# The raw input of a first residual turned on VectorE and moved inside SBUF, in place of TensorE transposes

### What is the reference?

```python
def first_block(x, g_mix, w_in, ...):            # x: (1, 512, 1024)
    h = rms_norm(x, g_mix[l])
    u, gb, gc, q, k, v = jnp.split(h @ w_in[l], splits, axis=-1)
    y_conv = gb * short_conv(gc * u, conv_w[l])
    y_attn = dilated_mixture(norm(q), norm(k), v)
    mix = jnp.concatenate([rms_norm(y_conv, ...), rms_norm(y_attn, ...)], axis=-1)
    x = x + mix @ w_out[l]                       # the first residual
    h = rms_norm(x, g_ffn[l])
    x = x + (jax.nn.silu(h @ w_gate[l]) * (h @ w_up[l])) @ w_down[l]
    return x                                     # then a second, hybrid layer
```

### What was edited?

Four `transpose` instructions on VectorE, one for each 128 tokens, turn every 32 x 32 block of `x_tok` into `xturn`; sixteen DMAs started by GpSimd then move the blocks to their partitions in `xT`. The tokens within a row of `xT` lie in another order, which the first residual addition undoes by its access pattern. `raw_turn` takes the place of `raw_evac`, and the order of VectorE's work ahead of the first `mix` is another one. `xturn` shares its place with `L`, so that the first `head_max` waits for the moves. `wo1` becomes two buffers.

```diff
+        xturn = at("xturn", [P, 4, KD, TB, 32], F32, A0 + 90112)
...
+            pool.wait_ge(xtn, TB)
+            for a in range(4):
+                for b in range(4):
+                    pool.dma_start(xT[32 * a:32 * a + 32].rearrange("p k (b n) -> p k b n", b=4)[:, :, b, :],
+                                   xturn[32 * b:32 * b + 32, a].rearrange("p k t j -> p k (t j)")).then_inc(xmv, 16)
...
-            def x_raw(k, bank):
-                transposes(bank, [x_tok[:, t, k * P:(k + 1) * P] for t in range(TB)]).then_inc(xt_mm, 1)
...
-                pe.wait_ge(xt_done, KD)
...
             project(Slot(0), each=h1_done)
-            for k in range(3):
-                x_raw(k, PB[2 + k])
...
             project(Slot(1))
-            pe.wait_ge(xt_done, 1)
-            for k in range(3, 6):
-                x_raw(k, (PB[6], PB[7], PB[2])[k - 3])
             project(Slot(2))
-            pe.wait_ge(xt_done, 5)
-            for k in range(6, KD):
-                x_raw(k, PB[k])
             freed(pe, Slot(0, 2))
             head_sums(0, Slot(1))
...
-            def raw_evac(ks):
-                for k in ks:
-                    dve.wait_ge(xt_mm, k + 1)
-                    v.tensor_copy(xT[:, k, :], (PB[2], PB[3], PB[4], PB[6], PB[7], PB[2], PB[6], PB[7])[k][:]
-                                  ).then_inc(xt_done, 1)
+            def raw_turn(ts):
+                for t in ts:
+                    v.transpose(xturn[:, :, :, t, :].rearrange("p a k j -> p k a j"),
+                                x_tok[:, t, :].rearrange("p (k a i) -> p k a i", k=KD, a=4)).then_inc(xtn, 1)
+            def raw_block(d):
+                return xT[:, d, :].rearrange("p (b t j) -> p t b j", b=4, t=TB)
+            def in_turn(t):
+                return t[:].rearrange("p (t b j) -> p t b j", b=4, t=TB)
...
+                if first:
+                    dve.wait_ge(xmv, 16 * 16)
                 if last:
                     head_max(i, masks1, lambda: split_lo(gb.next()))
...
-            raw_evac(range(3))
+            raw_turn(range(2))
             split_lo(Slot(0, 0).next())
+            raw_turn(range(2, TB))
+            split_lo(Slot(0, 1).next())
             steps_of_time()
             angles()
-            raw_evac(range(3, 6))
-            split_lo(Slot(0, 1).next())
-            raw_evac(range(6, KD))
             split_lo(Slot(0, 2).next())
             mix(0, True, False)
...
-                mark(TT(wo1[:], oc[:], rc[:], MU))
+                mark(TT(wo1[d % 2][:], oc[:], rc[:], MU))
...
-                mark(TT(xT[:, d, :], xT[:, d, :], wo1[:], AD))
+                mark(TT(in_turn(wo1[d % 2]), raw_block(d), in_turn(wo1[d % 2]), AD))
...
-                TT(xT[:, d, :], xT[:, d, :], wo2[d % 2][:], AD).then_inc(x1_rdy, 1)
+                TT(xT[:, d, :], wo1[d % 2][:], wo2[d % 2][:], AD).then_inc(x1_rdy, 1)
```

More of the change, by code:

```diff
@@ L193, in program @@
         nt1, nt2 = at("nt1", [P, S], F32, A0 + 4096), at("nt2", [P, S], F32, A0 + 6144)
-        wo1, wo2 = at("wo1", [P, S], F32, A0 + 8192), tuple(at(f"wo2{j}", [P, S], F32, A0 + 10240 + 4096 * j) for j in range(2))
+        wo1 = tuple(at(f"wo1{j}", [P, S], F32, A0 + 8192 + 4096 * j) for j in range(2))
+        wo2 = tuple(at(f"wo2{j}", [P, S], F32, A0 + 10240 + 4096 * j) for j in range(2))
         tga, tgb = at("tga", [P, KD, S], F32, A0), at("tgb", [P, KD, S], F32, A0 + 16384)
@@ L271, in program @@
         pe_pre, vec_cp, init_v, init_p = (sem(n) for n in ("pe_pre", "vec_cp", "init_v", "init_p"))
-        r0d, xt_mm, xt_done, sqa_rdy, sqd_rdy, tok_ln, tok_rs, tok_nw, xna, xnd, xn_mm, h1h, h1_done, vec_rdy, s5_cv = (
-            sem(n) for n in ("r0d", "xt_mm", "xt_done", "sqa_rdy", "sqd_rdy", "tok_ln", "tok_rs", "tok_nw", "xna", "xnd",
+        r0d, xtn, xmv, sqa_rdy, sqd_rdy, tok_ln, tok_rs, tok_nw, xna, xnd, xn_mm, h1h, h1_done, vec_rdy, s5_cv = (
+            sem(n) for n in ("r0d", "xtn", "xmv", "sqa_rdy", "sqd_rdy", "tok_ln", "tok_rs", "tok_nw", "xna", "xnd",
                              "xn_mm", "h1h", "h1_done", "vec_rdy", "s5_cv"))
```

### What did one profiled run look like?

One profiled execution on the slowest core, in us unless ns is written; L12 is line 12 of the kernel. 1 busy time (PEld: TensorE's weight loads), 2 busy tenths in 40 slices (PEclk: granted clock), 3 DMA queues, 4 the chain that ended last, 5 costly groups with the idle time before them and its releaser, 6 DMA issues.

```text
span 998.2 us, 14115 instructions
## 1 busy us (share of the span) xinstructions
PE 975.0 (98%) x4648; PEld 785.0 (79%) x4648; DVE 679.7 (68%) x1218; ACT 414.3 (42%) x671; POOL 171.2 (17%) x298
## 2 busy tenths in 40 slices
PE   7999999999999999999999999999999999999997
PEld 6877776677888888888888886888888887667886
DVE  7576695797666666645426668498987866765756
ACT  5454544544333232332312126945553235652343
POOL 3001101100000000865000001735660000000000
PEclk9999999999999999999999999999999999999999
DMA  7237657352533333244232323323233333642322
GB/s 230 85 91 228 166 169 184 87 150 76 170 104 104 91 98 105 85 147 135 99 105 84 105 75 105 87 84 86 64 87 103 97 92 85 167 117 74 101 89 85
DMA packets 146228, 112.22 MB, mean 112 GB/s; under 512 B 5100, under 2 KB 136428, under 8 KB 146188
## 3 DMA queue, kind: packets, MB, share of 16 engines
q1 hardware_dynamic: 138768, 85.83, 29.0%
q0 software_dynamic: 7184, 25.84, 9.8%
q10 hardware_dynamic: 236, 0.06, 0.0%
HBM read 99.65 MB, written 4.20 MB: 104 GB/s over the span
## 4 chain that ended last, share of the span: by engine, by line
PE 85%; DMA 6%; DVE 5%; issue 2%; ACT 2%; POOL 0%; DVEq 0%; SPq 0%; POOLq 0%
PE bank L622 17%; PE bank L624 16%; PE bank L623 16%; PE bank L882 4%; PE bank L881 4%; PE bank L883 4%; DMA pTd<-turned 3%; PE bank L606 2%; PE bank L607 2%; PE bank L608 2%; DMA mraw<-in_w_mod_dram 2%; PE bank L656 2%; PE bank L789 1%; PE bank L791 1%; PE bank L790 1%
## 5 line engine op out<-in xcount | busy, mean ns | idle before, releaser
L622 PE MATMUL bank<-hH,wH 128*128 128x512 f32 x840 | 330.1, 393 | 3.2 <-DVE wL L1581 3.1
L624 PE MATMUL bank<-hH,wL 128*128 128x512 f32 x840 | 327.8, 390 | 0.0
L623 PE MATMUL bank<-hL,wH 128*128 128x512 f32 x840 | 327.5, 390 | 0.0
L1581 DVE TENSOR_TENSOR wL<-raw,wH 128x1024 fp32r<-128x1024 f32 x155 | 196.4, 1268 | 137.8 <-ACT wH L1132 137.0
L1132 ACT ACTIVATE wH<-raw 128x1024 fp32r<-128x1024 f32 x155 | 164.0, 1058 | 273.7 <-PE bank L624 134.1
L622 PEld LDWEIGHTS bank<-hH,wH 128*128 128x128 f32 x840 | 158.2, 188 | 42.4 <-issue 9.2
L624 PEld LDWEIGHTS bank<-hH,wL 128*128 128x128 f32 x840 | 158.0, 188 | 33.0
L623 PEld LDWEIGHTS bank<-hL,wH 128*128 128x128 f32 x840 | 158.2, 188 | 32.1
L883 PE MATMUL bank<-aH,wL 128*128 (+1 forms) x160 | 62.3, 389 | 0.0
L882 PE MATMUL bank<-aL,wH 128*128 (+1 forms) x160 | 62.2, 389 | 0.0
L881 PE MATMUL bank<-aH,wH 128*128 (+1 forms) x160 | 62.2, 389 | 0.0
(11 more groups left out here) (479 smaller groups left out, 1482.1 us busy)
## 6 DMA issues: line engine op xcount, KB each, us to landing
raw<-in_w_in_dram SPq DMA_DIRECT2D x61, 512.0 KB, 3.6
mraw<-in_w_mod_dram POOLq DMA_DIRECT2D x24, 512.0 KB, 4.8
raw<-in_w_gate_dram SPq DMA_DIRECT2D x22, 512.0 KB, 3.7
raw<-in_w_up_dram SPq DMA_DIRECT2D x22, 512.0 KB, 3.7
raw<-in_w_down_dram SPq DMA_DIRECT2D x22, 512.0 KB, 3.2
raw<-in_w_out_dram SPq DMA_DIRECT2D x16, 512.0 KB, 3.8
pTd<-turned POOLq DMA_DIRECT2D x24, 320.0 KB, 6.4
x_tok<-in_x_dram SPq DMA_DIRECT2D x4, 512.0 KB, 5.2
```

Of the source, the lines that this page charges most:

```text
L622: mm(o, a, hH[:, k, :], start=(k == 0), stop=False)
L623: mm(o, a, hL[:, k, :], start=False, stop=False)
L624: ins = mm(o, b, hH[:, k, :], start=False, stop=(k == KD - 1))
L1581: TT(wL[s.par][:], raw[s.par][:], wH[s.par][:].bitcast(F32), SU).then_inc(lo_done, 1)
```

### What were the times without the change?

| what | before |
|---|---|
| time, median of 3 runs | 1000.41 us (997.51 to 1000.66) |
| span of the profiled execution | 998.2 us |
| TensorE matmuls busy | 975.0 us (98%), 4648 instructions |
| TensorE weight loads busy | 785.0 us (79%) |
| VectorE busy | 679.7 us (68%), 1218 instructions |
| ScalarE busy | 414.3 us (42%) |
| GpSimd busy | 171.2 us (17%) |
| chain that ended last, by engine | PE 85%, DMA 6%, DVE 5%, issue 2%, ACT 2% |
| software DMA queue (started by GpSimd) | 7184 packets, 25.84 MB |

### Faster or slower?

New time over old: 1.0052, so slower.

With the change the kernel takes 1004.06 us (median of 16 runs, 1002.46 to 1005.73) where the kernel before takes 1000.34 us (median of 16 runs, 995.72 to 1003.90). The ratio is 1.0052, 95% interval [1.0038, 1.0065]: about half a per cent slower. The profiled execution spans 1001.3 us, beside 998.2 us before.

What follows compares the result with a forecast made beforehand. The prediction took TensorE to bound the kernel where the change acts, with VectorE's new order deciding. It added 3.3 us of delay and about 1.3 us for a slow TensorE to 1000.4, giving 1005.0 us, range 999 to 1010.

Steps and rivals of the forecast that it cites:

- the 32 transposes are 3.5 us of TensorE's path: TensorE, raw transposes of 1.31, 1.31 and 0.87 us: they stand in its chain, so about 3.5 us is removed.
- the new order on VectorE decides: VectorE: fourth block's low half, ahead of the arithmetic, waits for ScalarE's high half; arithmetic ends near 37.7 instead of 31.2 us.
- the path runs through the sine and the copy of v: ScalarE: sine waits for the arithmetic; behind it a 1.28 us table load and the copy, ending near 39.8 us.
- The size of the wait: TensorE, done with the third projection near 33 us, idles almost 7 us; everything behind is 3.3 us later.
- The slow TensorE behind the idle stretch: TensorE after the idle stretch may run slow again: about 2 us more, somewhat more likely than not.
- the sixteen moves need no time in the sum: Moves start near 28 us and should land before their first waiter near 58; no time put on them.
- The sum: Whole kernel: 1000.4 + 3.3 + about 1.3 gives 1005.0 us; slower by over 0.3% 0.60.
- The other way the forecast allowed: Angles do not hold ScalarE, 3.5 us of transposes simply saved: 997 us; faster by over 0.3% given 0.14.

### Why was the prediction right?

The forecast was 1005.0 us, slower, and 1004.06 us was measured, with the ratio 1.0052 [1.0038, 1.0065] to the kernel before. The main cause is the one it named: the change puts the fourth weight slot's low half ahead of the angle arithmetic on VectorE; ScalarE's sine waits for the angles, the copy of v (the third projection) stands behind the sine, and TensorE stood 7.45 us waiting for that copy's bank before its next work, the head sums, and then ran at the lower clock.

- That the 32 transposes are 3.5 us of TensorE's path: right. The third projection ended at 33.1 us instead of 35.6, and the last eight transposes, 0.87 us, were no longer there. With the sine moved behind the copy of v, and so almost without the wait, the kernel took 995.72 us, ratio 0.9968 [0.9958, 0.9978].
- That the new order on VectorE decides: right. Put back in one line (the arithmetic ahead of that low half) the change took 999.29 us, ratio 0.9997 [0.9976, 1.0019]. The order alone in the kernel before, with its transposes, took 1006.19 us, 1.0077 [1.0053, 1.0101], though there a second wait, for the copies of the raw input, added about 0.8 us to it (an estimate: the copy of v ended at 42.13 us, and with the 0.15 us that lay between it and the head sums in the changed kernel these would have begun at 42.28 us; they began at 43.09).
- That the path runs through the sine and the copy of v: right. With VectorE's late arithmetic left alone and only the sine moved behind the copy, TensorE waited 0.78 us instead of 7.45.
- The size of the wait, forecast as almost 7 us and the head sums 3.3 us late: a little low. The wait was 7.45 us and the head sums 4.2 us late, 0.2 us of it from before the change acts. The arithmetic took 6.6 us, not the 6.05 us of the trace before; its start, forecast at 31.7 us, came at 31.66. The head sums began 0.15 us behind the end of the copy, where the forecast had put nothing.
- The slow TensorE behind the idle stretch, forecast at 2 us if it came: it came, and was worth 1.5 us. The granted clock was 0.54 from 40.6 to 44.2 us; with TensorE kept busy through the same wait it stayed at 1.00, the products behind it took 0.50 and 0.40 us instead of 0.79 and 0.63, and the kernel took 1001.68 us, ratio 1.0030 [1.0018, 1.0043].
- That the sixteen moves need no time in the sum: right for moves that start at 27.7 us, as here. With the arithmetic moved ahead of the last two block transposes the moves started at 34.3 us, ScalarE waited 7.5 us for a weight load, and the kernel took 1001.14 us, ratio 1.0019 [1.0005, 1.0034]; the same without the moves took 995.65 us, ratio 0.9979 [0.9959, 0.9998], though there two other loads also went out 6 us sooner. The forecast had looked only at the moves' first waiter, not at the loads that share the DMA engines with them.
- The sum, forecast as 3.3 us and 1.3 us, 4.6 us together: the two traces show 4.0 us at the head sums and 1.5 us of clock, 5.5 us at 44 us, both without the 0.2 us of the start. The medians differ by 3.7 us, the ratio of 1.0052 is 5.2 us. The terms were a little small; that the time still came within 1 us of 1005.0 us is in part luck, since the kernel before varied by 8 us from run to run.

The other way the forecast allowed, 997 us with the angles not holding ScalarE, is what the kernel does once the sine is moved: 995.72 us, and the ratio of 0.9968 on the 1000.34 us of the kernel before gives 997.1 us.

### What carries over to other kernels?

When work is taken from the engine that sets the time, read the order on the other engines as it will be afterwards: a step that waits in a queue holds everything behind it, needed or not. Here a 1.2 us low half, waiting 3.08 us for its input, held 6.6 us of arithmetic that was ready, and through a sine on a third engine a copy that had nothing to do with either. Before such a change, write down for each instruction that is moved what it waits for and who, in program order, stands behind it, and for each new DMA burst not only its own waiter but also the loads that fall into the same stretch.

### What did the runs show of the hardware that was not expected?

A wait's length alone did not tell whether TensorE's clock fell. Behind 7.45 us idle the grant was 0.54 (of 2.4 GHz, so nearly all at 1.2 GHz); in the kernel before, a wait of 2.38 us near 170 us was followed by a stretch at 0.83 in the mean; with the arithmetic put back ahead of the fourth slot's low half, a wait of 2.99 us left it at 1.00.

VectorE's small arithmetic took longer while GpSimd issued DMAs, and only in some operations. In the kernel after, two kinds side by side, while GpSimd issues the sixteen moves (27.74 to 36.96 us) and then two modulation loads (to 38.06 us):

```profile
32.10 0.27 DVE L1672 TENSOR_SCALAR sp<-sp 128x16 f32<-128x16 f32 x1
...
32.61 0.18 DVE L1674 SCALAR_TENSOR_TENSOR sp<-sp 128x16 f32<-128x16 f32 x1
...
34.92 0.32 DVE L1681 TENSOR_SCALAR spi<-spi 128x16 int32<-128x16 int32 x1
...
37.20 0.32 DVE L1703 TENSOR_SCALAR sp<-sp 128x16 f32<-128x16 f32 x1
37.55 0.17 DVE L1704 TENSOR_TENSOR sp<-sp 128x16 f32<-128x16 f32 x1
```

Five of the twelve tensor-scalar operations there took 0.22 to 0.32 us instead of 0.17, and no two-input one did. That is the half microsecond by which the forecast of the arithmetic was short. With the arithmetic ahead of the moves all of them took 0.17 us and the whole 6.06 us; so they did in the kernel before with the fourth slot's low half moved ahead of the arithmetic, just as late, where GpSimd issues nothing in that stretch. The Trainium skill's page "SBUF — State Buffer" (section "Who interferes with whom") says that copies and tensor-scalar operations of VectorE can use a port pair that GpSimd shares, and that whichever starts second waits; these rows agree with it, but no run here took the port apart from the DMAs themselves.

The first residual's additions read the raw input in runs of 32 elements instead of in a row, and that cost nothing: 686 ns for 128x512 before and after.
